# Projections of an encoder multiplied in float32 instead of three f16 products of split operands

## The diff under test

products() makes one matmul of float32 XT by the float32 chunk for each inner tile. The splitting, its scales and its semaphores go; XT is drained from PSUM by ScalarE and VectorE in turns. Projection chunks stay where they land, so a load waits until the chunk two earlier has been used. Of the output chunks, the first and the last get places in RING and the two between take the landing buffers after the last projections, each with a semaphore of its own. The mix of the attention is written once, scaled by 1/16, in place of two f16 parts. The waits of GpSimd on chunk_low are gone.

```diff
-        def chunk_parts(l, n):
+        def chunk_at(l, n):
 
             width = chunks[l][n][3] if n < n_proj[l] else 256
-            if n < n_proj[l]:
-                at = (27776, 17440)[l] + (2048, CHUNK)[l] * (n % 2)
+            c = n - n_proj[l]
+            if c == 0:
+                at = RING[:, (22528, 6144)[l]:]
+            elif c == 3:
+                at = RING[:, 20480:]
+            elif c > 0:
+                at = chunk_buf[(c - 1 + l) % 2]
             else:
-                at = ((22528, 6144)[l], 20480, 22528, 20480)[n - n_proj[l]]
-            return RING[:, at:at + KT * width].bitcast(F16).rearrange("p (a k f) -> p a k f", a=2, k=KT)
-
-        def chunk_staged(l, n):
-            width = chunks[l][n][3] if n < n_proj[l] else 256
-            return chunk_buf[n % 2][:, 0:KT * width].rearrange("p (k f) -> p k f", f=width)
+                at = chunk_buf[n % 2]
+            return at[:, 0:KT * width].rearrange("p (k f) -> p k f", f=width)
...
+        def wait_chunk_in(eng, l, n):
+
+            if n < n_proj[l]:
+                eng.wait_ge(chunk_in[l][n % 2], 16 * (n // 2 + 1))
+            else:
+                eng.wait_ge(w_out_in[n - n_proj[l]], 16 * (l + 1))
...
+            def used(m):
+                kind, i = chunks[l][m][:2]
+                wait_full(eng, l, (kind, i, 1))
+
             c = n - n_proj[l]
-            if l == 0 and n == 1:
-                wait_full(eng, 0, ("memT", 3))
             if c == 0:
                 if l == 0:
                     eng.wait_ge(bias_built, 3)
                 else:
                     eng.wait_ge(conv_done, 12)
-            elif c == 1:
+            elif c in (1, 2):
+                used(n_proj[l] - 3 + c)
+            elif c == 3:
                 if l == 0:
-                    eng.wait_ge(mix_ready[0], last_mix_round(0, len(block_kinds(0)) - 1))
+                    eng.wait_ge(max_ready[0], len([u for u in units[0] if not u[3]]))
                 else:
                     eng.wait_ge(num_full, 16)
-            elif c >= 2:
-                wait_full(eng, l, ("out", c - 2, 1))
             elif n >= 2:
-                kind, i = chunks[l][n - 2][:2]
-                wait_full(eng, l, (kind, i, 1))
+                used(n - 2)
...
                     if before:
                         before(k)
-                    for n, (a, b) in enumerate(((0, 0), (0, 1), (1, 0))):
-                        mm = nc.tensor.matmul(out, x[:, a, k, :], w[:, b, k, :], start=(k == 0 and n == 0),
-                                              stop=(k == KT - 1 and n == 2))
+                    mm = nc.tensor.matmul(out, x[:, k, :], w[:, k, :], start=(k == 0), stop=(k == KT - 1))
...
-                    pe.wait_ge(chunk_low, chunk_number(l, c))
-                    w = chunk_parts(l, c)
+                    wait_chunk_in(pe, l, c)
+                    w = chunk_at(l, c)
                     first = width - 256
                     if first:
                         bank = begin(l, ("gates", 0))
                         for t in range(TT):
-                            mm = products(bank[:, 16 * t:16 * t + 16], XT16[:, :, :, t * P:(t + 1) * P], w[:, :, :, 0:16])
+                            mm = products(bank[:, 16 * t:16 * t + 16], XT[:, :, t * P:(t + 1) * P], w[:, :, 0:16])
                         mm.then_inc(bank_full[l], 1)
                     for s in range(2):
                         bank = begin(l, (kind, i, s))
 
                         x_there = (lambda k: wait_drained(pe, l, ("xT", k))) if (c, s) == (0, 0) else None
                         if kind in "qkm":
-                            mm = products(bank, w[:, :, :, first + s * P:first + (s + 1) * P], XT16, x_there)
+                            mm = products(bank, w[:, :, first + s * P:first + (s + 1) * P], XT, x_there)
                         else:
                             for j in range(2):
...
-                    pe.wait_ge(chunk_low, chunk_number(l, n_proj[l] + c))
-                    w = chunk_parts(l, n_proj[l] + c)
+                    wait_chunk_in(pe, l, n_proj[l] + c)
...
-                            mm = products(bank[:, 256 * j:256 * j + 256], XT16[:, :, :, t * P:(t + 1) * P], w, there)
+                            mm = products(bank[:, 256 * j:256 * j + 256], XT[:, :, t * P:(t + 1) * P], w, there)
...
             def load_chunk(l, n):
-                if n >= 2:
-                    sp.wait_ge(chunk_low, chunk_number(l, n - 2))
-                sp.dma_start(chunk_staged(l, n), chunk_source(l, n)).then_inc(chunk_in[l][n % 2], 16)
+                wait_chunk_place(sp, l, n)
+                landed = chunk_in[l][n % 2] if n < n_proj[l] else w_out_in[n - n_proj[l]]
+                sp.dma_start(chunk_at(l, n), chunk_source(l, n)).then_inc(landed, 16)
...
-                    if l == 0 and n == 2:
+                    if l == 0 and n == 1:
...
-                load_chunk(l, n_proj[l])
-                load_chunk(l, n_proj[l] + 1)
+                for c in range(3):
+                    load_chunk(l, n_proj[l] + c)
...
-                load_chunk(l, n_proj[l] + 2)
+                load_chunk(l, n_proj[l] + 3)
                 if l == 0:
                     sp.wait_ge(mix_ready[l], last_mix_round(l, len(block_kinds(l)) - 1))
                 else:
                     wait_full(sp, l, ("hT", 5))
-                load_chunk(l, n_proj[l] + 3)
...
-
-            def high_out(l, name, k):
-
-                wait_full(act, l, name)
-                nc.scalar.activation(XT16[:, 0, k, :], bank_of(l, name), ACT.Copy, scale=X_SCALE).then_inc(t_high, 1)
-
-            def chunk_high_part(l, n):
-                act.wait_ge(chunk_in[l][n % 2], 16 * (n // 2 + 1))
-                wait_chunk_place(act, l, n)
-                nc.scalar.activation(chunk_parts(l, n)[:, 0], chunk_staged(l, n), ACT.Copy, scale=W_SCALE)\
-                    .then_inc(chunk_high, 1)
 
...
-                for k in range(KT):
-                    high_out(l, ("xT", k), k)
+                for k in range(0, KT, 2):
+                    drain(l, ("xT", k), XT[:, k, :])
...
-            def low_out(l, name, k):
-
-                dve.wait_ge(t_high, k + 1 + (0, KT + (KT if name[0] == "hT" else 0))[l])
-                nc.vector.scalar_tensor_tensor(out=XT16[:, 1, k, :], in0=bank_of(l, name), scalar=X_SCALE,
-                                               in1=XT16[:, 0, k, :], op0=ALU.mult, op1=ALU.subtract)\
-                    .then_inc(dve_drained[l], 1)
-
-            def chunk_low_part(l, n):
-                dve.wait_ge(chunk_high, chunk_number(l, n))
-                nc.vector.scalar_tensor_tensor(out=chunk_parts(l, n)[:, 1], in0=chunk_staged(l, n), scalar=W_SCALE,
-                                               in1=chunk_parts(l, n)[:, 0], op0=ALU.mult, op1=ALU.subtract)\
-                    .then_inc(chunk_low, 1)
 
...
                 if is_mem:
-                    pieces = [(XT16[:, :, 6:8, b * P:(b + 1) * P], PS[:, 6, 0:256].rearrange("p (i c) -> p i c", i=2))]
+                    pieces = [(XT[:, 6:8, b * P:(b + 1) * P], PS[:, 6, 0:256].rearrange("p (i c) -> p i c", i=2))]
                 else:
-                    pieces = [(XT16[:, :, 3 * r + i, :].rearrange("p a (r c) -> p a r c", c=GRID_W)
-                               [:, :, :, QC * b:QC * b + QC],
+                    pieces = [(XT[:, 3 * r + i, :].rearrange("p (r c) -> p r c", c=GRID_W)[:, :, QC * b:QC * b + QC],
                                PS[:, 6, i * P:(i + 1) * P].rearrange("p (r c) -> p r c", c=QC)) for i in range(3)]
                 for dst, src in pieces:
-                    ins = nc.vector.tensor_copy(dst[:, 0], src)
-                link(ins)
-                for dst, src in pieces:
-                    ins = nc.vector.scalar_tensor_tensor(out=dst[:, 1], in0=src, scalar=1.0, in1=dst[:, 0],
-                                                         op0=ALU.mult, op1=ALU.subtract)
+                    ins = nc.vector.tensor_scalar(dst, src, 1 / X_SCALE, None, ALU.mult)
                 ins.then_inc(mix_ready[l], 1)
 
             def attention(l):
...
                     dve.wait_ge(mlp_in, 16 * 8)
                     for m in range(12):
-                        if m % 2 == 0:
-                            chunk_low_part(1, m // 2 + 1)
                         convolve(m)
-                    chunk_low_part(1, 7)
                     gate_rows()
-                    chunk_low_part(1, 8)
                     forget_rows()
-                    chunk_low_part(1, 9)
-                    chunk_low_part(1, 10)
                     gate_sums()
-                    chunk_low_part(1, 11)
                     gate_maxima()
-                    chunk_low_part(1, 12)
                     gate_columns()
-                chunk_low_part(l, n_proj[l])
...
-                        nc.vector.scalar_tensor_tensor(out=part, in0=part, scalar=ALPHA * XW_SCALE,
+                        nc.vector.scalar_tensor_tensor(out=part, in0=part, scalar=ALPHA,
...
```

(85 more changed lines are left out.)

8 lines of the change are left out of this document (removed).

## What the kernel has to compute

```python
def reference(x, mem, w_mem_kv, ...):
    mem_kv = (mem @ w_mem_kv).reshape(B, N_MEM, 2, MEM_HEADS, MEM_DH)
    for layer in range(DEPTH):
        if layer % N_MIXERS == 0:
            proj = x @ na_w_in[j]            # (512, 1024) @ (1024, 2560)
            tok = neighbourhood_attention(q, k, v, na_rpb[j])
        else:
            proj = x @ ml_w_in[j]            # (512, 1024) @ (1024, 3344)
            tok = mlstm_mixer(proj[..., :ML_PROJ], ...)
        mixed = jnp.concatenate([tok, memory_attention(q_mem, mem_k, mem_v)], axis=-1)
        x = layer_norm(ALPHA * x + mixed @ w_out[layer], ln1_g[layer], ln1_b[layer])
        ffn = hierarchical_moe(x, ...)       # top 1 of 4 groups, then top 2 of 8 experts
        x = layer_norm(ALPHA * x + ffn, ln2_g[layer], ln2_b[layer])
```

## Baseline

| what | us |
|---|---|
| median of 3 runs | 1689.58 (1686.88 to 1691.39) |
| the profiled execution, its time and its span | 1686.2, 1684.3 |
| TensorE matmuls busy (all lines) | 1328.0 |
| VectorE busy, ScalarE busy | 632.8, 385.2 |
| ScalarE on high parts of chunks (L1087), x31 | 59.4 |
| VectorE, 150 to 175 us (attention of layer 0) | 24.48 of 25 |
| landing of one chunk of layer 0 (median) | 9.7 |

### Profiler output for the unedited kernel

How to read it: one execution, slowest core, us unless ns; L and a number is a source line. 1 busy time by engine, 2 the same in 40 slices (tenths; PEclk the granted TensorE clock), 3 DMA queues, 4 the chain that set the end, 5 groups by cost and what they waited for, 6 DMA issues and landing times.

```text
span 1684.3 us, 53882 instructions
## 1 busy us (share of the span) xinstructions
PE 1328.0 (79%) x22438; PEld 994.1 (59%) x22439; DVE 632.8 (38%) x1544; ACT 385.2 (23%) x843; POOL 79.5 (5%) x78
## 2 busy tenths in 40 slices
PE   7999988787878766573999999997887766777770
PEld 6646676565657655462448754665775555666560
DVE  2326955521212211114982456646222111111126
ACT  2224623211111111111434332232111111111111
POOL 1310000000000000003100010000000000000005
PEclk9999999899989989997999999998999889899895
DMA  9741047499999999997433200383899999999964
GB/s 308 210 136 30 2 193 308 170 422 426 422 423 421 426 421 423 422 425 255 86 103 100 80 1 1 136 336 130 334 427 423 422 421 424 423 422 422 425 263 153
DMA packets 127938, 478.83 MB, mean 284 GB/s; under 512 B 25681, under 2 KB 71008, under 8 KB 111488
## 3 DMA queue, kind: packets, MB, share of 16 engines
q1 hardware_dynamic: 105648, 450.72, 67.0%
q10 hardware_dynamic: 18624, 14.44, 2.6%
q0 software_dynamic: 3600, 12.74, 2.1%
HBM read 455.96 MB, written 18.77 MB: 282 GB/s over the span
## 4 chain that ended last, share of the span: by engine, by line
PE 39%; DMA 23%; DVE 12%; SPq 10%; ACTq 6%; issue 6%; ACT 3%; POOL 0%; DVEq 0%; POOLq 0%
PE PS L631 19%; SPq L970 9%; DMA RING<-in_moe_w 9%; DMA y_rows<-AREA 7%; PE PS L908 6%; DMA XT<-in_moe_w 6%; ACTq L1300 4%; PE PS L886 3%; PE PS L797 2%; DVE X L1462 1%; PE PS L576 1%; ACT AREA L1297 1%; SPq L973 1%; PE PS L829 1%; PE PS L857 1%
## 5 line engine op out<-in xcount | busy, mean ns | idle before, releaser
L886 PE MATMUL PS<-RING,AREA 128*32 128x128 f32 x12032 | 382.9, 287 | 120.2 <-DMA RING<-in_moe_w 80.1
L886 PEld LDWEIGHTS PS<-RING,AREA 128*32 128x32 f32 x12032 | 357.6, 116 | 159.8 <-issue 156.3
L1864 DVE TENSOR_TENSOR AREA<-PS,AREA 128x128 f32<-128x128 f32 x94 | 27.4, 291 | 670.4 <-ACT AREA L1292 386.1
L631 PE MATMUL PS<-RING,XT 128*128 128x256 f16 (+1 forms) x1728 | 184.9, 269 | 2.3 <-DVE XT L1416 1.0
L631 PEld LDWEIGHTS PS<-RING,XT 128*128 128x128 f16 x1728 | 162.7, 98 | 24.2 <-DVE XT L1350 1.8
L908 PE MATMUL PS<-RING,AREA 128*32 128x256 f32 x2048 | 138.0, 413 | 22.0 <-DMA RING<-in_moe_w 11.2
L631 PE MATMUL PS<-XT,RING 128*128 128x512 f16 x672 | 145.5, 379 | 2.7 <-DVE XT L1350 2.7
L857 PE MATMUL PS<-RING,AREA 128*32 128x256 f16 x3136 | 113.1, 283 | 10.0 <-DVE AREA L1833 4.8
L908 PEld LDWEIGHTS PS<-RING,AREA 128*32 128x32 f32 x2048 | 77.0, 116 | 65.0 <-issue 45.1
L631 PEld LDWEIGHTS PS<-XT,RING 128*128 128x128 f16 x672 | 65.6, 98 | 81.5 <-DVE RING L1356 2.9
L857 PEld LDWEIGHTS PS<-RING,AREA 128*32 128x32 f16 x3136 | 94.2, 101 | 13.0 <-issue 10.9
(11 more groups left out here) (218 smaller groups left out, 1375.6 us busy)
## 6 DMA issues: line engine op xcount, KB each, us to landing
RING<-in_moe_w SPq DMA_DIRECT2D x172, 2048.0 KB, 30.9
XT<-in_moe_w SPq DMA_DIRECT2D x20, 2048.0 KB, 31.4
AREA<-in_ml_w_in SPq DMA_DIRECT2D x12, 1024.0 KB, 5.2
y_rows<-AREA ACTq DMA_DIRECT2D x376, 32.0 KB, 5.8
AREA<-in_na_w_in SPq DMA_DIRECT2D x10, 1024.0 KB, 9.7
AREA<-in_w_out SPq DMA_DIRECT2D x8, 1024.0 KB, 5.3
y_rows<-RING POOLq DMA_DIRECT2D x8, 512.0 KB, 14.5
RING<-RING SPq DMA_DIRECT2D x16, 192.0 KB, 4.4
```

The lines of the kernel that those rows point to most:

```text
L631: mm = nc.tensor.matmul(out, x[:, a, k, :], w[:, b, k, :], start=(k == 0 and n == 0), stop=(k == KT - 1 and n == 2))
L886: mm = nc.tensor.matmul(PS[CAP * q:CAP * q + CAP, bank, 0:HF], xgT[l][:, k % (KT // GROUPS), k // (KT // GROUPS), :], w[:, k * FE + HF * q ...
```

## Expected

The prediction took TensorE to bound the kernel where the change acts: 1689.6 us before, plus 103 of TensorE work, less 11 given back, plus 1 of new waits, about 1783 us, range 1768 to 1799.

## Timing with the edit

Change in run time: +6.0%.

| | before | after |
|---|---|---|
| median of 3 runs, us | 1689.58 (1686.88 to 1691.39) | 1790.52 (1786.16 to 1795.26) |
| span of the profiled execution, us | 1684.3 | 1793.2 |
| TensorE matmuls busy, us | 1328.0 | 1444.0 |
| VectorE busy, ScalarE busy, us | 632.8, 385.2 | 549.4, 322.7 |

The changed kernel is slower: 1.060 times the time before, 95% interval 1.0551 to 1.0649, or 100.9 us. Its profile is of the slowest of its three executions (1795.3 us), so the spans of the two profiles differ by more, 108.9 us. Between the profiles TensorE gained 116 us of work; VectorE lost 83 and ScalarE 62.

What follows compares the result with a forecast made beforehand.

Steps and rivals of the forecast that it cites:

- TensorE is the limit of the projections: Projections of both layers and both output projections: TensorE busy throughout at full clock, with products() idling only 2.3 + 2.7 us.
- sparing VectorE and ScalarE there is mostly off the path: Chunk splitting in the projections: 71.1 us of VectorE and 59.4 us of ScalarE saved, mostly without shortening the kernel.
- The price of a float32 product: In products(), 256 columns: two passes of 216 ns, 432 ns together, against 330 ns for three f16 products.
- The sum of the chunks: All 31 chunks in products(): 13.8 us each, 428 us together.
- the gate columns: Gate products of layer 1: they bring the float32 total from 428 us for the chunks to about 433 us.
- The term for what is given back: Waits for VectorE at turned x and h, about 5 us, and layer 0's attention mixes, say 6 us: 11 us off.
- The new waits for loads: Chunks loaded straight into their only buffer: a microsecond or two of new waits, entered in the sum as 1 us.
- The delay was passed on whole: Experts behind the projections: their weights are in place before they start, so the whole delay reaches the kernel's end.
- The other side: Float32 product at 216 ns against 330: TensorE loses about 108 us, kernel ends near 1570 us; chance of faster 0.03.

## Afterwards

### Why the kernel became slower, and what the prediction got right and wrong

The main cause is the number of passes through TensorE. A float32 product of 256 or 512 columns took as long as four f16 products of its size, and it replaces three. The engine was the limit of every projection already: in the kernel before, products() idled 5.0 us beside 330.4 us of work. Now it works 447.0 us, 116.6 us more. Of these 108.9 us reach the end in the profiled executions; by the medians the kernel is 100.9 us slower. Two runs show it from both sides. With the changed kernel's products made of three 16-bit (bfloat16) passes each, and the arrangement of loads and buffers as changed, the time fell from 1790.5 to 1703.0 us. With a fourth f16 product added to the kernel before, and all its splitting kept, the time rose from 1687.6 to 1798.9 us, and its 512-column products took 195.6 us, the float32 ones 195.7. A smaller cause is the 16 gate columns of layer 1, whose float32 products took 11.1 us instead of 2.6 at a granted clock of 0.63 and slowed the chunk behind them by about 3 us; multiplied in 16 bits alone, they gave back 10 to 12 us.

The Trainium skill, page "FP8 and Floating Point Precision", section "TensorE Precision Notes", counts "True FP32: 4 passes through PE array". The trace agrees: 13.8 to 13.9 us for a chunk at full clock, where one f16 pass of it takes 10.5 / 3 = 3.5 us.

Point by point:

- The forecast that TensorE is the limit of the projections, and that sparing VectorE and ScalarE there is mostly off the path, was right. With the splitting of 23 chunks put back beside the float32 products, VectorE's busy time from 48 to 172 us rose from 7.6 to 32.4 us and ScalarE's from 7.2 to 21.9 us, and TensorE still filled 124.00 of 124.00 us. Only at the start of layer 1's projections did it cost: TensorE waited 1.9 us for XT, and the six chunks up to the gates took 86.4 us instead of 82.5.
- The price of a float32 product was right: 432 ns for 256 columns, read from the memory keys' matmuls, whose 16 products left 32 records. 13.8 us a chunk was forecast, and 13.8 to 13.9 us are seen at full clock. The sum of the chunks was still 8 us short, 428 us forecast and 435.9 measured, mostly because the clock was taken as full throughout: the first chunk of layer 0 took 15.1 us at a mean granted clock of 0.93, the first output chunk of layer 0 16.3 us at 0.86, and the one behind the gates 16.8 us at 0.84.
- The term of the sum that was mis-sized most is the gate columns. About 5 us was forecast for them (433 us in all less 428 us for the chunks, without a working), 11.06 us was measured, and the chunk behind them took 16.76 us for want of the clock. Together that is 11.3 us over the kernel before, where some 2 were counted. With the gate columns alone put back to three 16-bit passes the stretch took 2.55 us, the chunk behind 13.98 us and the kernel 1778.5 us. With float32 kept but 128 columns in each product, the stretch took 7.3 us at full clock. A record of the 16-column stretch took 11.06 / 64 = 173 ns with the clock at 0.63; at 1.00, with 128 columns, 7.31 / 64 = 114 ns, so 16 columns should need no more than that; an f16 matmul of 16 columns with its load took 2.56 / 96 = 27 ns. The columns alone do not set these times, since eight times the columns took less, at the higher clock. What is left is the load of 128 float32 weights ahead of each record (weight loads filled 10.91 of the 11.00 us) and the clock; that the load sets the pace was not tried apart. With four f16 products in place of each float32 one, the gates took 3.4 us at full clock, so the price of four f16 products does not hold for them.
- The Trainium skill, page "TensorE: Matmul & The Clock Gate", section "Weight-path perf modes — Fast Weight Load (FWL) and DoubleRow", says that the fast weight load is used for 128 weights unless the type is FP32. The trace agrees in kind: single loads last 98 ns in f16 and about 192 ns in float32, at full clock.
- The term for what is given back was somewhat too high. 11 us were forecast: 5 for the waits for VectorE before products(), and 6 in layer 0's attention, where each mix is written once instead of twice. In the profiles the stages outside the products got 8.5 us shorter before the last one (0.9 + 5.2 + 1.6 + 0.8), and the last one 1.8 us longer. The attention of layer 0 went from 89.2 to 84.0 us, and writing each mix twice again made it 88.8. The idle time before products(), which is part of these stages, fell by 4.3 us (5.0 to 0.7).
- The new waits for loads, one or two microseconds in the forecast, did not come: no wait for DMA stands before products(). With three passes a product, and so a faster TensorE, it waited 3.9 us once.
- The delay was passed on whole, as forecast: the two stages behind the output projections took 540.7 and 568.9 us against 542.3 and 567.1.
- The other side was that the two records of a float32 product might be two products, and the kernel end near 1570 us. It did not hold: a chunk of 16 products has 32 records and takes 13.8 us. Its sum was also off: at 330 less 216 ns for each of 32 products in 31 chunks it is 113 us, not 108, and the end would have been near 1565 us.

The predicted 1783 us is 7.5 us under the measured 1790.5, near the spread of its three executions, 1786.2 to 1795.3 us. In the profiled executions, 108.9 us apart where 93 was forecast, the terms can be told: TensorE's work came out 14 us over its 103 (6 in the gates, 3 in the chunk behind them, 5 in the other chunks), 4 us less was given back, and the wait of 1 us did not come; that accounts for the difference to within 2 us. How much of the low clock stands in the median execution is not shown. It is no fixed amount: with the splitting put back the gates took 8.7 us, and with the gate columns in 16 bits the first chunk and the first output chunk of layer 0 ran at full clock. The errors of the work and of what is given back point the same way, too low, and do not cancel.

### What to carry to other kernels

Price a change of operand type on the engine that is the limit, in column passes per product, and take the price from a matmul of that type that the profile already has; count its instructions against the source, since a float32 product leaves two records. What other engines are spared is worth only what the waits show: here 83 us of VectorE and 62 us of ScalarE bought some 9 us. Look at products with few columns apart from the rest, because the price per column does not hold for them: here the 16-column ones went from 2.6 to 11.1 us, where the wide ones grew by a third.

### What the runs showed of the hardware that was not expected

- The gate stretch had TensorE busy without a gap (11.00 of 11.00 us), and the granted clock still fell to 0.63 in it; the engine had run float32 products of 512 columns at 1.00 until then. With 128 columns in each product, or with three 16-bit passes of 16 columns, it stayed at 1.00. In the run with the splitting put back, the 16-column float32 stretch took 8.7 us at a granted clock of 0.82.
- 16-bit (bfloat16) matmuls of 512 columns on every second word took 225 ns each, against 216 ns for f16 operands without gaps. Type and gaps were not tried apart.
- Gate products of 16 columns took 3.4 us as four f16 products each and 11.1 us in float32 (7.3 us in float32 with 128 columns at full clock), while products of 256 and 512 columns cost the same both ways.
- A wait of 1.9 us at the start of layer 1's projections, in the run with the splitting put back, was followed by 4 us at a granted clock of 0.57, while a wait of 2.7 us at the same place of the kernel before was followed by 1.00. A wait of 3.9 us in layer 0, in the run with three passes a product, was followed by 11 us at 0.87.
- The loads of float32 weights took longer where the clock was lower: 192 ns for the median one at 1.00, 333 ns in the gate stretch at 0.63.
